# Experts in units of 64 slots on two column groups of TensorE

## What was changed

A unit of 64 slots takes the place of the block of 128. A stationary operand has 64 columns, and two products that follow each other write partitions 0 to 63 and 64 to 127 of one PSUM bank: w1 on one half and w3 on the other, or the two halves of w2's columns. The output stage now writes the rows of `h2_d` already split into a high and a low float16 half; a unit's gather brings the high halves of its 64 rows to one half of the partitions and the low halves to the other, so that 8 float16 transpositions do for both. VectorE copies gate and up out of PSUM, and four transpositions bring them side by side before SiLU and the product. The scattering addition goes by half rows, from two buffers in turn.

Experts are ordered with the four groups alternating, and an empty unit is put between two neighbours of the same group. The program goes by experts: the first unit, the second, and a loop over the rest; an expert of one unit has a branch of its own. In each of the first two units VectorE and ScalarE do the unit's steps with three of the next expert's six pieces put between them. The weight pieces are loaded w1 and w3 in turn.

```diff
 KE = D_EXP // P
-MAX_BLOCKS = (2 * SEQ + NE * (P - 1)) // P + 1
+UNIT = P // 2
+MAX_UNITS = 2 * SEQ // UNIT + NE
...
+                dve.wait_ge(h_hi, START + t + 1)
+                nc.vector.scalar_tensor_tensor(hs_lo[j], b[f"h2{j}"], X_SCALE, hs_hi[j], ALU.mult, ALU.subtract).then_inc(h_lo, 1)
...
+                act.wait_ge(h_st[j], START + 16 * half(t))
+                nc.scalar.activation(hs_hi[j], b[f"h2{j}"], ACT.Copy, scale=X_SCALE).then_inc(h_hi, 1)
...
-            link(V.tensor_scalar(b["nbi"].bitcast(I32), ps[:, 1, 0:NE], float(P - 1), None, ALU.add))
-            link(V.tensor_scalar(b["nbi"].bitcast(I32), b["nbi"].bitcast(I32), 7, None, ALU.arith_shift_right))
+            link(V.tensor_scalar(b["nbi"].bitcast(I32), ps[:, 1, 0:NE], float(UNIT - 1), None, ALU.add))
+            link(V.tensor_scalar(b["nbi"].bitcast(I32), b["nbi"].bitcast(I32), 6, None, ALU.arith_shift_right))
...
+            link(V.memset(b["same"][:, 0:1], 0.0))
+            link(V.tensor_tensor(b["same"][:, 1:NE], b["grp"][:, 0:NE - 1], b["group"][:, 1:NE], ALU.is_equal))
+            link(V.tensor_tensor(b["same"], b["same"], b["has"], ALU.mult))
+            link(V.tensor_tensor(b["same"], b["same"], b["nb"], ALU.add))
...
+    def ranks(eng, first, second, alone, rest, last):
+
+        def one(r, buf, final=False):
+            n0, n1, end = units_of(eng, r)
+            first(r, n0 if not isinstance(r, int) else 0, buf, final)
+            if alone:
+                with eng.If(flag(eng, r + TAB_ONE) == 1):
+                    alone(r, n0 if not isinstance(r, int) else 0, buf, final)
+            with eng.If(flag(eng, r + TAB_MORE) == 1):
+                second(r, n1, buf, final)
+            with eng.If(flag(eng, r + TAB_MANY) == 1):
+                with eng.Fori(n1 + 1, end) as n:
+                    rest(r, n, buf)
+            if final:
+                last(r, end - 1, buf)
+        one(0, 0)
+        with eng.If(flag(eng, TAB_ANY) == 1):
+            with eng.Fori(0, cell(eng, TAB_TWOS, 1, NE // 2 - 1)) as i:
+                one(2 * i + 1, 1)
+                one(2 * i + 2, 0)
+        with eng.If(flag(eng, TAB_ODD) == 1):
+            one(cell(eng, TAB_NEXT_LAST, 1, NE - 2), 1)
+        top = cell(eng, TAB_LAST, 1, NE - 1)
+        for at, buf in ((TAB_ODD_LAST, 1), (TAB_EVEN_LAST, 0)):
+            with eng.If(flag(eng, at) == 1):
+                one(top, buf, final=True)
...
+                for n in range(NP):
+
+                    sp.wait_ge(w_lo, START + NP * r - NP + n + 1)
                     sp.sem_inc(g["alone"], 1)
                     load_piece(sp, g, e, n)
...
+            def pair(i):
+                for j in range(2):
+                    gather(2 * i + 4 + j, j, 4 * i + 2 * j + 4)
+                    scatter(2 * i + j, j, 4 * i + 2 * j + 5)
...
+            def copy_x(u):
+                act.wait_ge(x_tr, START + u + 1)
+
+                act.wait_ge(up_mm, START + u)
+                nc.scalar.activation(xT, ps[:, 2, :].bitcast(F16), ACT.Copy).then_inc(x_cp, 1)
 
...
+            def evict(n):
+                dve.wait_ge(up_mm, START + n + 1)
+
+                dve.wait_ge(h_tr, START + n)
+                nc.vector.tensor_scalar(b["gu"], ps[:, 0, :], 1.0, None, ALU.mult).then_inc(up_ev, 1)
 
+                nc.vector.scalar_tensor_tensor(by_chunk(b["h"]), gate_up[:, :, 1, :], 1.0 / (W_SCALE * X_SCALE), by_chunk(b["s"]),
+                                               ALU.mult, ALU.mult).then_inc(h_d, 1)
...
+            def first(r, n, buf, final):
+                started = isinstance(r, int)
+                if not started:
+                    hidden(n - 1)
+                    h_low(n - 1)
+                if not final:
+                    split(r + 1, 1 - buf, 0, 1)
+                evict(n)
+                if not final:
+                    split(r + 1, 1 - buf, 1, 2)
+                if not started:
+                    scale_y(n - 1)
+                if not final:
+                    split(r + 1, 1 - buf, 2, HALF)
+
+            def alone(r, n, buf, final):
+                if not final:
+                    split(r + 1, 1 - buf, HALF, NP)
+
+            def second(r, n, buf, final):
+                hidden(n - 1)
+                h_low(n - 1)
+                if not final:
+                    split(r + 1, 1 - buf, HALF, N13)
+                evict(n)
+                if not final:
+                    split(r + 1, 1 - buf, N13, N13 + 1)
+                scale_y(n - 1)
+                if not final:
+                    split(r + 1, 1 - buf, N13 + 1, NP)
+
+            def rest(r, n, buf):
+                hidden(n - 1)
+                h_low(n - 1)
+                evict(n)
+                scale_y(n - 1)
+
...
-            def product(out, high, low, buf, at, first, last):
-
-                pe.matmul(out, high, part(buf, whi, at, 512), start=first, stop=False)
-                pe.matmul(out, high, part(buf, wlo, at, 512), start=False, stop=False)
-                return pe.matmul(out, low, part(buf, whi, at, 512), start=False, stop=last)
-
-            def up(bank, off, buf):
+            def product(bank, high, low, at, first, last):
+
+                for n, (side, w) in enumerate(((high, whi), (high, wlo), (low, whi))):
+                    for m in range(2):
+                        mm = pe.matmul(ps[m * UNIT:(m + 1) * UNIT, bank, :], side, w[:, at[m]:at[m] + 512],
+                                       start=first and n == 0, stop=last and n == 2)
+                return mm
+
+            def up(n, r, buf):
+                pe.wait_ge(x_cp, START + n + 1)
+                pe.wait_ge(up_ev, START + n)
                 for k in range(KD):
-                    mm = product(ps[:, bank, :], xh[:, k * P:(k + 1) * P], xl[:, k * P:(k + 1) * P], buf,
-                                 off + k * D_EXP, k == 0, k == KD - 1)
+                    if k % 4 == 0:
+                        pe.wait_ge(w_lo, START + NP * r + 2 + k // 2)
+                    at = [buf * WSZ + (k // 4 * 2 + m) * PIECE + k % 4 * D_EXP for m in range(2)]
+                    mm = product(0, xT[:, k * P:k * P + UNIT], xT[:, k * P + UNIT:(k + 1) * P], at, k == 0, k == KD - 1)
                 mm.then_inc(up_mm, 1)
 
-            def down(n):
-                rank, buf = rank_of(pe, n), buffer_of(pe, n)
+            def down(n, ranks_in, buf):
                 pe.wait_ge(h_lo, START + n + 1)
                 pe.wait_ge(y_ev, START + n)
-                pe.wait_ge(lo2, START + N2 * rank + N2)
+                pe.wait_ge(w_lo, START + NP * ranks_in)
                 for k in range(KE):
-                    for c in range(2):
-                        mm = product(ps[:, 5 + c, :], hh[:, k * P:(k + 1) * P], hl[:, k * P:(k + 1) * P], buf,
-                                     W13 + k * D + c * 512, k == 0, k == KE - 1)
+                    at = [buf * WSZ + W13 + k * D + m * 512 for m in range(2)]
+                    mm = product(5, hh[:, k * UNIT:(k + 1) * UNIT], hl[:, k * UNIT:(k + 1) * UNIT], at, k == 0, k == KE - 1)
                 mm.then_inc(y_mm, 1)
 
             def transposes_h(n):
+                pe.wait_ge(up_ev, START + n + 1)
+                pe.wait_ge(h_d, START + n)
+                for c in range(KE):
+                    mm = pe.transpose(ps[:, 4, c * P:(c + 1) * P], b["gu"][:, c * P:(c + 1) * P], idn[:])
                 mm.then_inc(h_tr, 1)
 
+            def first(r, n, buf, final):
+                up(n, r, buf)
+                transposes_x(n + 1 if not isinstance(r, int) else 1)
+                if not isinstance(r, int):
+                    down(n - 1, r, 1 - buf)
+                transposes_h(n)
+
+            def rest(r, n, buf):
+                up(n, r, buf)
+                transposes_x(n + 1)
+                down(n - 1, r + 1, buf)
+                transposes_h(n)
+
...
```

More of the change, by code:

```diff
@@ L214, in _ @@
             for table in (g["h2_d"], g["x1_d"]):
-                sp.dma_start(table[SEQ:SEQ + P, :], spare).then_inc(rows_st, 16)
+                for n in range(2):
+                    sp.dma_start(table[SEQ + n * P:SEQ + (n + 1) * P, :], spare).then_inc(rows_st, 16)
             sp.wait_ge(rows_done, 1 + 4 * THIRDS)
@@ L1113, in phase_output @@
                      + [(n, 256) for n in ("yhi", "ylo", "ahi", "alo")]
-                     + [(f"{n}{j}", s) for n, s in (("yT", 512), ("at", 512), ("xt", D), ("x1", D), ("h2", D)) for j in range(2)]
+                     + [(f"{n}{j}", s) for n, s in (("yT", 512), ("at", 512), ("xt", D), ("x1", D), ("h2", D), ("hs", D)) for j in range(2)]
                      + [("t0", D), ("t1", D), ("x1n", D), ("h2T", D)])
@@ L1135, in phase_output @@
     o_mm, o_act, v, pw = sem("e_o_mm"), sem("e_o_act"), sem("e_v"), sem("e_pw")
+    h_hi, h_lo = sem("e_h_hi"), sem("e_h_lo")
+    hs_hi, hs_lo = ([b[f"hs{j}"].bitcast(F16)[:, n * D:(n + 1) * D] for j in range(2)] for n in range(2))
     h_tr, h_ev, r_mm, lg = sem("e_h_tr"), sem("e_h_ev"), sem("e_r_mm"), sem("e_lg")
```

(145 more changed lines are left out.)

379 lines of the change are left out of this document (122 added, 257 removed).

## The program it belongs to

```python
def hier_moe(xf, wg, bg, we, be, w1, w3, w2):        # xf (2048, 1024)
    g_logits = (xf @ wg + bg)                        # 4 groups, the top one is taken
    e_logits = (xf @ we + be).reshape(T, 4, 8)       # 8 experts in each, the top two are taken
    ...
    def run_block(args):
        xblk, e = args                               # w1, w3 (1024, 512), w2 (512, 1024)
        h = jax.nn.silu(xblk @ w1[e]) * (xblk @ w3[e])
        return h @ w2[e]
    ...
    return jax.ops.segment_sum(y_assign, tok_sorted, num_segments=T)   # gate * y, summed by token
x = layer_norm(ALPHA * x + g2 * y, ln2_g, ln2_b)
```

## Where the time went without the edit

| quantity | before |
|---|---|
| time, median of three runs | 2291.37 us |
| profiled execution, its own time | 2295.78 us |
| profiled execution, span of the trace | 2294.0 us |
| TensorE products busy | 1854.1 us (81%) |
| TensorE weight loads busy | 1092.0 us (48%) |
| VectorE busy | 1548.8 us (68%) |
| ScalarE busy | 1000.4 us (44%) |
| GpSimd busy | 397.5 us (17%) |
| transfers | 383.55 MB, mean 167 GB/s |
| weight pieces loaded for experts | 186 of 1024.0 KB, 14.9 us to landing |
| blocks (scalings of an expert's output) | 50 |

### One profiled run, no edit

One profiled execution on the slowest core, in us unless ns is written; L12 is line 12 of the kernel. 1 busy time (PEld: TensorE's weight loads), 2 busy tenths in 40 slices (PEclk: granted clock), 3 DMA queues, 4 the chain that ended last, 5 costly groups with the idle time before them and its releaser, 6 DMA issues. The chain is left out here.

```text
span 2294.0 us, 42108 instructions
## 1 busy us (share of the span) xinstructions
PE 1854.1 (81%) x12218; PEld 1092.0 (48%) x12221; DVE 1548.8 (68%) x1960; ACT 1000.4 (44%) x1274; POOL 397.5 (17%) x375
## 2 busy tenths in 40 slices
PE   3389999974418999699994299999999888999957
PEld 0067677652207777455553145454444444444522
DVE  2366666646987999577776843566677888764637
ACT  2022223227747888422221222445556666543416
POOL 0000000000001222122221312222323333222113
PEclk7689999987658999888986599999999999999979
DMA  9611111011115111143331554788789999985737
GB/s 380 255 41 44 64 37 46 28 47 37 37 48 191 60 59 50 65 138 110 113 116 58 208 186 100 241 280 284 237 312 304 374 376 371 377 282 155 237 83 257
DMA packets 152762, 383.55 MB, mean 167 GB/s; under 512 B 17200, under 2 KB 29904, under 8 KB 148608
## 3 DMA queue, kind: packets, MB, share of 16 engines
q1 hardware_dynamic: 137872, 328.79, 38.9%
q0 software_dynamic: 14832, 54.01, 9.7%
HBM read 313.51 MB, written 69.26 MB: 167 GB/s over the span
## 5 line engine op out<-in xcount | busy, mean ns | idle before, releaser
L1813 DVE SCALAR_TENSOR_TENSOR arena<-arena 128x2048 f32 (+1 forms) x186 | 421.6, 2289 | 110.6 <-ACT arena L1757 52.5
L1893 PE MATMUL ps<-arena 128*128 x1200 | 459.0, 383 | 45.1 <-DVE arena L1813 44.6
L1894 PE MATMUL ps<-arena 128*128 x1200 | 458.4, 382 | 0.0
L1895 PE MATMUL ps<-arena 128*128 x1200 | 458.0, 382 | 0.0
L596 PE MATMUL ps<-arena 128*128 128x256 f16 (+1 forms) x2448 | 327.7, 297 | 25.0 <-DVE arena L481 21.7
L1751 ACT ACTIVATE arena<-arena 128x2048 f32 (+1 forms) x124 | 233.2, 1908 | 146.3 <-DMA arena<-w 61.8
L596 PEld LDWEIGHTS ps<-arena 128*128 128x128 f16 x2448 | 242.7, 100 | 104.9 <-issue 18.9
L1893 PEld LDWEIGHTS ps<-arena 128*128 128x128 f16 x1200 | 118.0, 98 | 187.2 <-issue 61.3
L1895 PEld LDWEIGHTS ps<-arena 128*128 128x128 f16 x1200 | 118.3, 99 | 140.5 <-issue 4.1
L1894 PEld LDWEIGHTS ps<-arena 128*128 128x128 f16 x1200 | 118.1, 98 | 131.6 <-issue 3.5
L1757 ACT ACTIVATE arena<-arena 128x2048 f32 (+1 forms) x62 | 117.5, 1907 | 73.1 <-DMA arena<-w 54.3
(11 more groups left out here) (286 smaller groups left out, 2956.1 us busy)
## 6 DMA issues: line engine op xcount, KB each, us to landing
arena<-w SPq DMA_DIRECT2D x186, 1024.0 KB, 14.9
arena<-w_mod SPq DMA_DIRECT2D x12, 2048.0 KB, 17.4
h_d<-arena SPq DMA_DIRECT2D x17, 512.0 KB, 3.0
x_d<-arena SPq DMA_DIRECT2D x17, 512.0 KB, 2.6
arena<-x SPq DMA_DIRECT2D x8, 1024.0 KB, 5.5
arena<-x SPq DMA_DIRECT2D x16, 512.0 KB, 4.5
arena<-x_d SPq DMA_DIRECT2D x16, 512.0 KB, 4.9
out<-arena SPq DMA_DIRECT2D x16, 512.0 KB, 3.4
```

What stands on the lines that cost most here:

```text
L1813: return nc.vector.scalar_tensor_tensor(dst, src, scale, high, ALU.mult, ALU.subtract)
L1893: pe.matmul(out, high, part(buf, whi, at, 512), start=first, stop=False)
L1894: pe.matmul(out, high, part(buf, wlo, at, 512), start=False, stop=False)
L1895: return pe.matmul(out, low, part(buf, whi, at, 512), start=False, stop=last)
```

## On the chip

New time over old: 1.027, so slower.

The changed kernel takes 2353.70 us, the median of four runs (2351.27 to 2355.69), against 2291.68 us before: the ratio is 1.027, 95% interval [1.0253, 1.0288]. It is slower by 62 us; the forecast was 2,205 us.

A forecast was written before the change was run, and what follows sets the result against it. TensorE was taken to bound the expert stage, some 900 us; 198 us for transfer-bound experts, 570 us for the others and some 30 us at the ends made about 800. Saving 100 less 15 us gave 2,205 us, range 2,130 to 2,300.

The forecast's parts named there:

- A pair of products runs in the time of one: Expert stage, TensorE: 36 x 0.215 = 7.7 us plus 1.8 us makes 9.5 us a unit; about 80 units, 760 us.
- 17.1 us: Expert stage before the change: predicted TensorE time for a block of 128 slots, 72 products plus transposes; 50 blocks, 855 us.
- The rival that the halves would not run side by side: Expert stage, TensorE: 80 units at about 17.2 us each, 1,376 us, ending near 2,770 us; no chance of its own.
- a pair at 0.25 us: Expert stage, TensorE: a pair of products takes 0.25 us, leaving about 2,280 us; no chance of its own.
- VectorE needs 9.1 us a unit: Expert stage: three splits of 2.29 us plus 2.2 us of steps; some units slip, 15 us for that and longer routing.
- Ten light experts stay near 19.6 us each: Expert stage: full transfer queues keep ten experts near 198 us; the other 21, about 60 units, take 570 us.
- The longer routing is small: Routing before the expert products: its added time shares the 15 us allowed for slipping units too.
- The pass added in the output stage hides under TensorE: Output stage: the added pass was expected to hide under TensorE; no separate time was given.

## Afterwards

### Why the prediction was wrong

**The main cause.** The work that every expert brings once no longer hides under TensorE, and the splits of the next expert's weights are the largest part of it. Six pieces take VectorE 6 x 2.287 = 13.7 us. In an expert of one block of 128 slots VectorE's own steps were another 3.9 us (1.28, 1.22 and twice 0.69 us by their groups in the trace), 17.6 us against 16.85 us of TensorE: the splits were all but covered. In an expert of one unit of 64 slots the steps are another 2.3 us, 16.0 us against 9.15 us. With all but a sixteenth of each split left out from the third expert on, the changed kernel fell by 87 us, from 2353.7 to 2266.6, and the kernel before by 17 us, to 2277.1. So without full splits the change gains some 10 us (2266.6 us is one run, on another chip than the 2277.1); with them it loses 62 us. The length of the splits isn't the whole of it: with every split in place, but the copy of gate and up put before them on VectorE and fewer table loads on TensorE's sequencer (which loads an expert's table cells and branches before its products), the kernel took 2299.9 us, 54 us less. These causes lie over each other: shortening the splits takes away more than the whole loss, and mending the order around them takes away most of it.

**Where it shows.** By the starts of units in the trace, 14 of the 31 experts have one unit and 8 have two. In the changed kernel the 14 take 16.4 us each, though their unit needs 9.15 us of TensorE. Seven of the eight (the last expert has none after it) take 25.7 us, though theirs need 18.3 us, and in the kernel before such an expert was one block, 16.85 us where nothing waited. The nine experts of three units and more lost nearly as much each: 6.1 us, against 7.2 us at one unit and 7.4 us at two. So the price is paid at every change of expert, and not by the small experts alone. With the short splits 1.6 us of it came back in an expert of three units and more, 2.6 us at one unit and 5.6 us at two.

VectorE's timeline over two experts of one unit, which start at 1537.17 and 1549.98 us (L1879 with 128x2048 is the split, L1891 the copy of gate and up, L1907 the scaling of the output, L1895 and L1879 with 128x256 the hidden values):

```profile
1541.00 2.29 DVE L1879 SCALAR_TENSOR_TENSOR arena<-arena 128x2048 f16<-128x2048 f32 x1 [1.37 <-ACT arena L1814]
1544.16 0.69 DVE L1891 TENSOR_SCALAR arena<-ps 128x512 f32<-128x512 f32 x1 [0.86 <-PE ps L1971]
1547.64 2.29 DVE L1879 SCALAR_TENSOR_TENSOR arena<-arena 128x2048 f16<-128x2048 f32 x1 [2.79 <-ACT arena L1814]
1549.85 0.74 DVE L1907 SCALAR_TENSOR_TENSOR arena<-ps,gslot,arena 128x512 f32 x1
1550.51 8.88 DVE L1879 SCALAR_TENSOR_TENSOR arena<-arena 128x2048 f16<-128x2048 f32 x4
1559.32 0.42 DVE L1895 SCALAR_TENSOR_TENSOR arena<-ps,arena 128x256 f32<-128x256 f32 x1
1560.21 0.42 DVE L1879 SCALAR_TENSOR_TENSOR arena<-arena 128x256 f16<-128x256 f32 x1 [0.48 <-ACT arena L1831]
```

TensorE in the same stretch:

```profile
1549.98 4.47 PE L1971 MATMUL ps<-arena 128*64 128x512 f16 x24 [2.02 <-DVE arena L1879]
1555.05 2.78 PE L1971 MATMUL ps<-arena 128*64 128x512 f16 x24 [0.59 <-DVE arena L1879]
1557.76 0.62 PE L1963 MATMUL ps<-idh,arena 128*128 128x128 f16 x8
1560.77 4.47 PE L1971 MATMUL ps<-arena 128*64 128x512 f16 x24 [2.39 <-DVE arena L1879]
```

The unit of 1549.98 us starts when its first two pieces are split and stops in its middle for the next two. The last 24 products, with w2 for the unit before, wait for hidden values that VectorE takes up only after four splits in a row. The next unit starts at 1570.03 us, 20 us later. The first 24 products take 4.47 us where the next 24 take 2.78 us, which is the lower clock after a gap (the granted clock was 0.50 from 1552 to 1554 us and 1.00 from 1556 to 1558 us).

Point by point:

- *A pair of products runs in the time of one, 9.5 us a unit, about 80 units, 760 us.* Right: 9.15 us, 80 units, 732 us. (The block before was 16.85 us and not 17.1 us, so TensorE saved 110 us.) The Trainium skill, TensorEngine Tiling (Array Packing), "Theoretical Speedup", gives up to 2x for a small dimension up to 64; the trace agrees, with 48 products in 5.37 us instead of 10.3 us. The rival that the halves would not run side by side, at 2,770 us, fell with it, and so did a pair at 0.25 us: pairs stand 0.216 us apart.
- *VectorE needs 9.1 us a unit, three splits and 2.2 us of steps, so some units slip: 15 us for that and the routing.* This is the step that failed. The prediction took the mean over 80 units, where 9.1 us of VectorE just fit under a unit, and gave what slips less than 15 us. In an expert of one unit all six splits fall on that unit, 16.0 us against 9.15 us. In an expert of two units the work does fit, but nothing is left over for waits between the engines (VectorE's splits waited 95.5 us for ScalarE's in all), and it took 25.7 us instead of 18.3 us. The gaps and the lower clock behind them cost 216 us in the stretch of products, 160 us more than the 56 us before, and that is more than the 110 us that TensorE saved.
- *Ten light experts stay near 19.6 us each, set by transfers, and the other 21, with 60 units, take 570 us.* The split into light and heavy was wrong: 22 experts have one or two units. So was the limit: ScalarE's splits waited 0.0 us for weights in the changed kernel. Transfers stand close behind, though. With only a sixteenth of each split done they made ScalarE wait 87 us, and the third of three experts of one unit in a row still took 17.7 and 18.5 us. So shorter splits alone, at 2266.6 us, didn't reach the forecast 2,205 us either.
- *No term for what TensorE's sequencer does between experts.* The program goes by experts, with five table loads and several branches in each. Two loads and one branch less, on TensorE alone, took 38 us off (2315.4 us).
- *No term for the order on VectorE within a unit.* The copy of gate and up stood behind a split that itself waits for ScalarE. The copy put before the splits took 48 us off (2305.9 us). The Trainium skill, TensorEngine Tiling (Array Packing), "PSUM Bottleneck", says that tiling speeds up TensorE but not the emptying of PSUM. The trace agrees: a VectorE instruction that reads 128x512 from PSUM takes 0.69 us before and after. But the 28.3 us that the transpositions of gate and up waited came from the copy's place in the order, since they fell to 0.6 us when it was put first.
- *The longer routing is small.* It was 14.4 us up to the first expert product, by the profile, nearly all of the 15 us that were to cover the slips too: VectorE ends its routing steps 11.8 us later (1300.9 and 1312.7 us), and the first unit's rows are now copied before the first split.
- *The pass added in the output stage hides under TensorE.* About right: its last routing product starts at 1242.8 us before and 1244.9 us after.

With the copy first and the fewer table loads together, the kernel takes 2299.9 us, ratio to before 1.0028 [1.0018, 1.0037]. The gaps that these two take away lay over each other and over the splits: 54 us, where the sum would be 86 us, and 128 us of waits for splits remain. Whether the new order of the experts, with the groups alternating, takes part in the loss wasn't tried by itself, nor how much of the 59 us at the lower clock could be saved alone.

### What to carry to other kernels

When an engine's work per step is halved, look at what was hidden under a whole step on the other engines, and price it for each group of steps in the order in which it is done, not as a mean over all steps: here six splits of 2.29 us for each expert, which don't fit under an expert of one unit and leave no slack under one of two. Where two engines come out equal, at 9.1 and 9.15 us, expect every wait between them to show in the time. Work that comes once per group (loading weights, splitting them, table loads, branches) doesn't shrink with the step, and a limit that was just covered comes forward. Before building on a faster engine, leave that fixed work out of the kernel as it is: it gained only 17 us there, which says that nearly all of it was covered, and the cover is what the change gives up.

### What the runs showed of the hardware

The sequencer's work between experts has a price of its own in the profile. Of the line that loads an expert's three cells, and of the branch around the loop over the rest (duration ns, least, median and most):

```profile
L1712 PEldq TENSOR_LOAD <-blk_tab x93: 295/302/1342, 1321.5 to 2250.9; - x93
```

```profile
L1725 PEldq COMPARE_BRANCH  x31: 66/212/4960, 1352.4 to 2270.9; - x31
```

A load takes 0.30 us, and with the register steps around it the next starts 0.75 us later; a branch takes 0.21 us, but once 4.96 us. Where TensorE waits for nothing else, it stands idle some 3.4 us between two experts, and with the long branch 8.1 us. The profile calls this "issue":

```profile
1446.49 0.65 PE L1998 MATMUL ps<-idn,arena 128*128 128x128 f32 x4
1455.26 6.94 PE L1971 MATMUL ps<-arena 128*64 128x512 f16 x48 [8.11 <-issue]
```

The windows of that gap and of what follows it (us; busy us and instructions of PE, its weight loads, VectorE, ScalarE and GpSimd; granted clock, share of DMA, GB/s):

```profile
1430.00:1446.40 16.40, 14.68 (x138) 7.62 (x134) 5.19 (x6) 7.34 (x7) 5.00 (x7) 1.00 0.30 49
1447.00:1455.20 8.20, 0.15 (x2) 0.00 (x0) 8.20 (x5) 7.25 (x5) 4.33 (x2) 0.78 0.98 342
1455.30:1458.50 3.20, 3.20 (x16) 1.43 (x18) 3.20 (x3) 0.00 (x0) 0.34 (x1) 0.50 1.01 321
1459.00:1462.00 3.00, 3.00 (x30) 1.47 (x26) 1.23 (x2) 2.16 (x2) 0.00 (x0) 1.00 1.06 289
```

The same 48 products that take 5.37 us in a long expert took 6.94 us behind this gap: the granted clock was 0.50, 1.2 GHz, when they began, after TensorE had stood still, and 1.00 again before they ended. So a gap costs more than its length, 59 us in all behind 157 us of waits.
